# A residual network in float32 on one core: the gate and up products of the feed-forwards as two by two blocks with seven block products

## The chip, the cores and the metric

One Trainium2 chip, one of its eight cores. The metric is the time of one execution on the device in microseconds (us), the median over runs; lower is better.

## The reference, cut to what matters

Two blocks of transformer layers, one after the other, on a single sequence of 512 tokens with 1024 features. Each of the two blocks has two layers. Between the mixers (a recurrent one with attention and convolution, a gated linear attention, a sparse attention), which this change leaves alone, stand six feed-forwards with 2816 hidden features:

```python
def _swiglu(x, w_gate, w_up, w_down):
    return (jax.nn.silu(x @ w_gate) * (x @ w_up)) @ w_down
...
def conv_ffn(h, w_up, conv_w, conv_b, w_down):
    T = h.shape[1]
    a, b = jnp.split(h @ w_up, 2, axis=-1)
    a_pad = jnp.pad(a, ((0, 0), (CONV_WIDTH_2 - 1, 0), (0, 0)))
    a = sum(a_pad[:, j:j + T] * conv_w[j] for j in range(CONV_WIDTH_2)) + conv_b
    return (jax.nn.silu(a) * b) @ w_down
```

Four of the six are of the first kind (gu1 and gu2 in each layer of the first block, factor 0.5 on the sum), two of the second (gu3), with three taps over time on the gate. Each has an RMS norm of x ahead of it and a residual sum behind it.

## The kernel before, in words

All data lies features by tokens: x is 8 chunks of 128 features by 512 tokens and stays in SBUF for the whole execution. Weights come from HBM as tiles of 128 output features. A product is exact to nearly float32: weight and source are each split into a rounded part (`hi`, made by a Copy on ScalarE, ACT) and a rest (`lo`, made by a subtraction on VectorE, DVE), and each 128x128 block of weights costs three matmuls, hi by hi, hi by lo and lo by hi (lines 453 to 455), of 512 columns each.

`chain` (line 338) runs a row of products between two mixers. There are five chains; their products are of three kinds. A **gated** product makes 22 pairs of tiles, a gate tile and an up tile, each of 8 blocks, so 48 matmuls for a pair; `multiply_gate` (line 857) scales the two banks by the norm (`rstd`), `open_gate` (line 846) applies Silu, the two are multiplied and split again into `hid_hi` and `hid_lo`, the source of the next product. In gu3 three taps (lines 871 to 875) come between. A **residual** product (down: 8 tiles, each in two halves of 11 blocks; or the projection out of a mixer: 8 tiles of 8 blocks) adds its tile to x (`add_residual`, line 828), makes the gained source of the next product from it, and adds its squares to a sum for the next norm (`square_added`, line 820). A **projected** product writes its tiles for a mixer or, with 256 columns, projects the memory (source `mem`).

What orders the work: each engine has a list of its own, in order, and semaphores between them. In step i ScalarE rounds the weights of tile i+1 and then serves tile i; VectorE subtracts for tile i+1 (line 534) and then evicts tile i. SyncE loads weights into four slots in turn, a slot as soon as its last matmul is done. TensorE (PE) waits for `tile_split` (the rest of the weights is there), `bank_free` (the bank was read) and, in the first tile of a product, for each chunk of the source. The norm comes late: the sum of squares goes through one matmul by ones (line 463) within the first tile, and ScalarE makes Ln and Exp of it (lines 488, 490), each with an ACT_TABLE_LOAD. Middle tiles of gated and residual products run in loops of two or four, the rest is written out. GpSimd (POOL) works only in mixers and in the projection of the first block (`shift_tokens`, line 632).

## Time and profile before

| what | us |
|---|---|
| median of 3 runs | 3426.71 (3426.07 to 3429.78) |
| profiled execution, span from its first to its last instruction | 3422.6 |
| PE busy | 3326.1 |
| DVE busy | 1746.2 |
| ACT busy | 1271.6 |
| POOL busy | 334.0 |

The profile is of one execution of its own. Its own time is known by its span alone; the 4.1 us between the span and the median of the runs lie around the first and the last instruction, or in the spread of runs. Matmuls overlap: a matmul of 512 columns is listed with some 390 ns, while the next one starts long before that has passed. The pace of PE is therefore read from starts in the timeline and not from busy time.

### The profile page before, as it was taken

The numbers are of one execution on the slowest core, as the hardware profiler recorded it, in microseconds if no ns is written. First come the engines' busy times: TensorE is split into PE (matmuls) and PEld (weight loads), VectorE is DVE, ScalarE is ACT, GpSimd is POOL, SyncE is SP. The second block draws the span as 40 slices with busy tenths as digits, with TensorE's granted clock in tenths as the row PEclk, the third lists the DMA queues.
The fourth block names the chain that finished last, engine by engine and source line by source line (L and its number), as shares of the span: only waits on it lengthen the run. The fifth ranks groups of instructions, "written<-read, shape, count | busy, mean of one in ns | idle before, by whom it ended". The sixth has DMA issues, their size and how long they took to land. (4 is left out here: it accounts for less than half of the span.)

```text
span 3422.6 us, 52494 instructions
## 1 busy us (share of the span) xinstructions
PE 3326.1 (97%) x21166; PEld 2725.5 (80%) x21166; DVE 1746.2 (51%) x2634; ACT 1271.6 (37%) x1871; POOL 334.0 (10%) x277
## 2 busy tenths in 40 slices
PE   7999999899999999999999999989999998899998
PEld 5888879788888888878878888877888876678886
DVE  4444365564443444355474443456665354766652
ACT  3222356742223222245753232335233242643221
POOL 0000224500000000051610000010000001400000
PEclk9999999999999999999999999999999999999999
DMA  3233320033332223231013332322323241023232
GB/s 112 93 97 104 110 80 10 15 102 98 93 106 91 94 96 105 92 104 38 16 62 98 94 104 97 124 68 74 98 94 108 87 138 72 14 93 97 93 109 76
DMA packets 73608, 295.76 MB, mean 86 GB/s; under 512 B 8160, under 2 KB 9056, under 8 KB 72288
## 3 DMA queue, kind: packets, MB, share of 16 engines
q1 hardware_dynamic: 73440, 293.32, 26.1%
q8 instruction: 131, 2.15, 0.3%
q14 instruction: 37, 0.30, 0.0%
HBM read 291.19 MB, written 2.10 MB: 86 GB/s over the span
## 5 line engine op out<-in xcount | busy, mean ns | idle before, releaser
L453 PE MATMUL bank<-src_hi,tile_hi 128*128 128x512 f32 x2736 | 1078.7, 394 | 6.0 <-DVE tile_lo L534 4.7
L455 PE MATMUL bank<-src_hi,tile_lo 128*128 128x512 f32 x2736 | 1065.8, 390 | 0.0
L454 PE MATMUL bank<-src_lo,tile_hi 128*128 128x512 f32 x2736 | 1065.6, 389 | 0.0
L534 DVE TENSOR_TENSOR tile_lo<-raw_tiles,tile_hi 128x1024 fp32r<-128x1024 f32 (+1 forms) x486 | 625.2, 1311 | 75.6 <-ACT tile_hi L483 59.3
L453 PEld LDWEIGHTS bank<-src_hi,tile_hi 128*128 128x128 f32 x2736 | 514.2, 188 | 126.2 <-issue 12.5
L454 PEld LDWEIGHTS bank<-src_lo,tile_hi 128*128 128x128 f32 x2736 | 514.4, 188 | 111.7 <-issue 6.7
L455 PEld LDWEIGHTS bank<-src_hi,tile_lo 128*128 128x128 f32 x2736 | 514.3, 188 | 107.9
L483 ACT ACTIVATE tile_hi<-raw_tiles 128x1024 fp32r<-128x1024 f32 (+1 forms) x486 | 526.1, 1111 | 69.1 <-DMA raw_tiles<-in_b_in 34.3
L453 PE MATMUL bank<-hid_hi,tile_hi 128*128 128x512 f32 x1312 | 510.8, 389 | 0.2
L454 PE MATMUL bank<-hid_lo,tile_hi 128*128 128x512 f32 x1312 | 510.5, 389 | 0.0
L455 PE MATMUL bank<-hid_hi,tile_lo 128*128 128x512 f32 x1312 | 510.4, 389 | 0.0
L453 PEld LDWEIGHTS bank<-hid_hi,tile_hi 128*128 128x128 f32 x1312 | 246.3, 188 | 54.3 <-DVE tile_lo L534 3.5
L455 PEld LDWEIGHTS bank<-hid_hi,tile_lo 128*128 128x128 f32 x1312 | 246.3, 188 | 51.3
L454 PEld LDWEIGHTS bank<-hid_lo,tile_hi 128*128 128x128 f32 x1312 | 246.3, 188 | 51.1
L851 ACT ACTIVATE temps<-temps 128x512 f32<-128x512 f32 x88 | 55.8, 634 | 575.9 <-DVE temps L865 575.9
L865 DVE TENSOR_TENSOR temps<-bank,temps 128x512 f32<-128x512 f32 x88 | 60.8, 691 | 406.1 <-PE bank L455 406.1
L832 DVE SCALAR_TENSOR_TENSOR x_res<-bank,x_res 128x512 f32<-128x512 f32 (+1 forms) x80 | 55.3, 691 | 402.9 <-PE bank L455 402.9
L824 ACT ACTIVATE src_hi<-temps 128x512 fp32r<-128x512 f32 (+1 forms) x72 | 45.6, 634 | 543.3 <-DVE temps L836 543.3
L569 DVE TENSOR_TENSOR big<-bank,hspace 128x512 f32<-128x512 f32 x78 | 54.0, 692 | 201.2 <-PE bank L455 183.7
L880 DVE TENSOR_TENSOR hid_lo<-temps,hid_hi 128x512 f32 (+1 forms) x132 | 91.4, 693 | 120.2 <-ACT hid_hi L855 120.2
L853 ACT ACTIVATE temps<-temps,par 128x512 f32<-128x512 f32 x44 | 31.9, 725 | 288.8 <-DVE temps L875 288.8
L855 ACT ACTIVATE hid_hi<-temps 128x512 f32 (+1 forms) x132 | 83.6, 634 | 121.8 <-DVE temps L878 121.8
(343 smaller groups left out, 3170.7 us busy)
## 6 DMA issues: line engine op xcount, KB each, us to landing
raw_tiles<-in_gu SPq DMA_DIRECT2D x264, 512.0 KB, 3.5
raw_tiles<-in_down SPq DMA_DIRECT2D x96, 704.0 KB, 4.1
raw_tiles<-in_w_in SPq DMA_DIRECT2D x46, 512.0 KB, 3.5
raw_tiles<-in_a_in SPq DMA_DIRECT2D x17, 512.0 KB, 3.5
raw_tiles<-in_w_out SPq DMA_DIRECT2D x16, 512.0 KB, 3.5
raw_tiles<-in_w_mem SPq DMA_DIRECT2D x16, 512.0 KB, 3.5
masks<-in_masks SPq DMA_DIRECT2D x4, 1948.0 KB, 8.1
raw_tiles<-in_b_in SPq DMA_DIRECT2D x9, 512.0 KB, 3.6
```

The costliest lines, as they stand in the source:

```text
L453: nc.tensor.matmul(bank, wh, hi[:, kk, 0:p.n], start=(kk == 0), stop=False)
L454: nc.tensor.matmul(bank, wh, lo[:, kk, 0:p.n], start=False, stop=False)
L455: mm = nc.tensor.matmul(bank, wl, hi[:, kk, 0:p.n], start=False, stop=last and (p.kind == "gated" or s == p.h - 1))
L483: nc.scalar.activation(self.tile_hi[:, t, 0:kc * P], self.tile_raw[:, t, 0:kc * P], ACT.Copy).then_inc(hi_ready, 1)
L534: v.tensor_tensor(self.tile_lo[:, t, 0:kc * P], self.tile_raw[:, t, 0:kc * P], self.tile_hi[:, t, 0:kc * P].bitcast(F32), ALU.subtract).th ...
L569: v.tensor_tensor(p.dst[:, p.place(i), 0:p.n], p.banks_of(banks, k)[0], self.rstd_of(p), ALU.mult).then_inc(bank_free, 1)
L824: nc.scalar.activation(chunk(self.src_hi, i), self.temps[:, 4 + k % 2, :], ACT.Copy).then_inc(own["next_hi"], 1)
L832: v.scalar_tensor_tensor(chunk(self.x, i), p.banks_of(self.banks, k)[0], float(p.factor), chunk(self.x, i), ALU.mult, ALU.add).then_inc(ow ...
L851: nc.scalar.activation(one, one, ACT.Silu).then_inc(own["activated"], 1)
L855: nc.scalar.activation(chunk(self.hid_hi, i), prod, ACT.Copy).then_inc(own["hid_hi_ready"], 1)
L865: v.tensor_tensor(gate, bank[0], rstd, ALU.mult).then_inc(own["gate_ready"], 1)
L880: v.tensor_tensor(chunk(self.hid_lo, i), prod, chunk(self.hid_hi, i).bitcast(F32), ALU.subtract).then_inc(own["hid_ready"], 1)
```

## The change

A gate tile and an up tile are taken as one pair of 2 by 2 blocks: rows are the gate and the up tile, columns the first and the second four chunks of features; the source is split into two halves of features by two halves of tokens (256 columns, `HALF`). Seven block products in place of eight make the result, each of 4 blocks of weights by three matmuls of 256 columns, so 84 matmuls of 256 columns for 48 of 512. For that:

- POOL, which had nothing in gated stages, adds and subtracts four quarters of weights per pair (`add_weights`, 128x512 each). Three quarters of the four of a tile pair are used straight (1536 columns to split), the four sums (2048 columns, two halves of 1024) are split as well.
- The differences of the source are made where the source is made (`pair_source`): the source itself, where chunks of the first four hold, in place of their second token half, the difference of the two halves, and three further halves `turn_hi` and `turn_lo` (768 columns per pair of chunks). The chunks are taken in the order 0, 4, 1, 5, 2, 6, 3, 7.
- Two of the seven products go on in banks that already hold another one, after ScalarE (`keep_...`, four copies of 128x256) or VectorE (`first_half`, first instruction of `scale_gate`) read the bank: PE waits for `kept` ahead of the fourth product and for `read_out` ahead of the sixth and the seventh. Evictions are 256 columns wide. The rstd is applied to the gate only; the up half gets it in the down product (`by_rstd`: one more DVE multiplication of 128x512 per tile).
- A feed-forward is done in two parts, 11 pairs and a down product of 8 tiles of 11 blocks, then again, for room in SBUF. The second part uses the first one's norm.
- Slots for raw weights are 3 and no longer 4 (2048 columns each, one DMA of 1024 KB per pair), rounded weights have 2 places and no longer 4, so ScalarE's split of unit u waits for `unit_done` of unit u-2.
- No loops are left; all is written out.

Of the seven, the product of the first straight block stands first and that of the first sum second. The core of the diff:

```diff
+def feed_forward(up, down, layer, factor, next_gain, taps=None, tap_bias=None):
+    half = KF // 2
+    out = []
+    for part in range(2):
+        out.append(Product("gated", (up, layer * KF + part * half, KD), half, "x", same_norm=part == 1, offset=part * half, taps=taps, tap_bias=tap_bias))
+        out.append(Product("residual", (down, layer * 2 * KD + part, half), KD, "hid", stride=2, factor=factor, by_rstd=True,
+                           next_gain=next_gain if part else None, squared=part == 1))
...
-    SLOTS = 4
-    SLOT = 11 * P
...
+                            nc.tensor.matmul(bank, wh, hi, start=start and j == 0, stop=False, skip_group_check=True)
+                            nc.tensor.matmul(bank, wh, lo, start=False, stop=False, skip_group_check=True)
+                            mm = nc.tensor.matmul(bank, wl, hi, start=False, stop=(j == KD // 2 - 1), skip_group_check=True)
+                        return mm
+                    pe.wait_ge(tile_split, u + 1)
+                    product(first_bank, straight, 0, lambda j: source(j, 0), True, of=0).then_inc(multiplied, 1)
+                    pe.wait_ge(sum_split, 2 * n + 1)
+                    product(carried, combined, 0, lambda j: source(j, 1), True, of=0).then_inc(multiplied, 1)
+                    product(single[0], straight, 1, lambda j: source(4 + j, 0), True, of=1).then_inc(multiplied, 1)
+                    pe.wait_ge(kept, 4 * n + 2)
+                    product(carried, combined, 1, lambda j: source(4 + j, 1), False, of=1).then_inc(multiplied, 1)
+                    pe.wait_ge(sum_split, 2 * n + 2)
+                    product(first_bank, combined, 2, lambda j: turn(j, 0), False, turned=True).then_inc(multiplied, 1)
+                    if i == 0 and p.normed:
+                        sum_of_squares(p)
+                    pe.wait_ge(read_out, 2 * n + 1)
+                    product(single[1], straight, 2, lambda j: turn(j, 2), True, turned=True).then_inc(multiplied, 1)
+                    pe.wait_ge(read_out, 2 * n + 2)
+                    product(first_bank, combined, 3, lambda j: turn(j, 1), False, turned=True).then_inc(unit_done, 1)
+                for u, (p, i) in enumerate(units):
+                    if u >= 2:
+                        pe.wait_ge(bank_free, u - 1)
+                    if p.kind == "gated":
+                        pair(u, p, i)
                     else:
-                        repeat(pe, 1, p.m, 4, tile)
+                        tile(u, p, i)
+                    if i and p.heads:
+                        self.sum_heads(pe, own, p, i)
+                        self.prepare_sums(pe, own, i)
+                    if i and p.decays:
+                        self.decay_products(pe, own, p, i)
...
+                def split_hi(u):
+                    act.wait_ge(landed[u % R], 16 * (u // R + 1))
+                    if u >= 2:
+                        act.wait_ge(unit_done, u - 1)
+                    nc.scalar.activation(self.tile_hi[:, u % 2, 0:width(u)], self.tile_raw[:, u % R, 0:width(u)], ACT.Copy).then_inc(hi_ready, 1)
+                def split_sums_hi(u):
+                    n, slot = units[u][0].pairs + units[u][1], sum_slot(u)
+                    for half in range(2):
+                        act.wait_ge(added_up, 4 * n + 3 + half)
+                        at = slice(2 * half * QUARTER, 2 * (half + 1) * QUARTER)
+                        nc.scalar.activation(self.sum_hi[:, slot, at], self.sum_raw[:, slot, at], ACT.Copy).then_inc(sum_hi_ready, 1)
...
+                        if k == 0:
+                            split_hi(0)
+                for u, (p, i) in enumerate(units):
+                    if u < last:
+                        split_hi(u + 1)
+                    if p.kind == "gated":
+                        self.keep_first(act, own, u, p, i)
+                        if is_pair(u - 1):
+                            self.hidden_hi(act, own, *units[u - 1])
+                        self.keep_carried(act, own, u, p, i)
+                    elif is_pair(u - 1):
+                        self.hidden_hi(act, own, *units[u - 1])
+                    if is_pair(u + 1):
+                        split_sums_hi(u + 1)
+                    if p.kind == "gated":
+                        self.keep_late(act, own, u, p, i)
+                    if i == 0 and p.normed:
...
+                def split_lo(u):
+                    dve.wait_ge(hi_ready, u + 1)
+                    if is_pair(u):
+                        dve.wait_ge(added_up, 4 * (units[u][0].pairs + units[u][1] + 1))
+                    v.tensor_tensor(self.tile_lo[:, u % R, 0:width(u)], self.tile_raw[:, u % R, 0:width(u)],
...
+                    for k in range(KD):
+                        dve.wait_ge(src_hi_ready, k + 1)
+                        v.tensor_tensor(self.hid_lo[:, k, :], self.mix[:, k, :], self.hid_hi[:, k, :].bitcast(F32), ALU.subtract).then_inc(src_ready, 1)
+                        if k == 0:
+                            split_lo(0)
+                for u, (p, i) in enumerate(units):
+                    if is_pair(u - 1):
+                        self.multiply_gate(dve, own, u - 1, *units[u - 1])
+                    if u < last:
+                        split_lo(u + 1)
+                    if is_pair(u - 1):
+                        self.hidden_lo(dve, own, *units[u - 1])
+                    if p.kind == "gated":
+                        self.first_half(dve, own, u, p, i)
+                        split_sums_lo(u + 1, 0)
+                        split_sums_lo(u + 1, 1)
...
+    def add_weights(self, pool, own, landed, u, p, i):
+        g, n, R = self.nc.gpsimd, p.pairs + i, self.SLOTS
+        added_up = own["added_up"]
+        raw = lambda block: self.tile_raw[:, u % R, block * QUARTER:(block + 1) * QUARTER]
+        total = lambda block: self.sum_raw[:, n % 2, block * QUARTER:(block + 1) * QUARTER]
+        pool.wait_ge(landed, 16 * (u // R + 1))
+        if n >= 2:
+            pool.wait_ge(own["multiplied"], 6 * (n - 2) + 2)
+        g.tensor_tensor(total(0), raw(3), raw(2), ALU.add).then_inc(added_up, 1)
+        if n >= 2:
+            pool.wait_ge(own["multiplied"], 6 * (n - 2) + 5)
+        pool.wait_ge(added_up, 4 * n + 1)
+        g.tensor_tensor(total(2), total(0), raw(0), ALU.subtract).then_inc(added_up, 1)
+        pool.wait_ge(added_up, 4 * n + 2)
+        g.tensor_tensor(total(1), raw(1), total(2), ALU.subtract).then_inc(added_up, 1)
+        if n >= 2:
+            pool.wait_ge(own["unit_done"], self.unit_of_pair[n - 2] + 1)
+        g.tensor_tensor(total(3), raw(0), raw(3), ALU.subtract).then_inc(added_up, 1)
...
+    def keep_late(self, act, own, u, p, i):
+        n = p.pairs + i
+        _, carried, single = self.pair_banks(u)
+        for k, bank in enumerate((carried, single[1])):
+            act.wait_ge(own["multiplied"], 6 * n + 4 + 2 * k)
+            act.wait_ge(own["read_out"], 2 * n + 1 + k)
+            self.nc.scalar.activation(self.kept_halves(n)[0], bank, ACT.Copy).then_inc(own["kept"], 1)
...
+    def pair_source(self, dve, own, gain, k, fed, turns, between=None):
+        v, t, j = self.nc.vector, PAIRED[k], k // 2
+        early, late, raw = self.temps[:, 4, :], self.temps[:, 5, :], self.turns_raw
+        n, step = turns + j, own["turn_step"]
+        one, g = self.x[:, t, :], gain[:, t:t + 1]
+        if k % 2 == 0:
+            v.tensor_scalar(early[:, 0:HALF], one[:, 0:HALF], g, None, ALU.mult).then_inc(step, 1)
+            v.tensor_scalar(self.late_half, one[:, HALF:T], g, None, ALU.mult).then_inc(step, 1)
+            dve.wait_ge(step, 3 * n + 2)
+            v.tensor_tensor(early[:, HALF:T], self.late_half, early[:, 0:HALF], ALU.subtract).then_inc(own["next_ready"], 1)
+        else:
+            v.tensor_scalar(late, one, g, None, ALU.mult).then_inc(own["next_ready"], 1)
+            dve.wait_ge(own["next_ready"], fed + k + 1)
+            v.tensor_tensor(raw[:, 0:HALF], late[:, HALF:T], early[:, HALF:T], ALU.subtract).then_inc(step, 1)
+            v.tensor_tensor(raw[:, HALF:2 * HALF], late[:, HALF:T], self.late_half, ALU.subtract)
+        dve.wait_ge(own["next_hi"], fed + k + 1)
+        v.tensor_tensor(self.src_lo[:, t, :], self.temps[:, 4 + k % 2, :], self.src_hi[:, t, :].bitcast(F32), ALU.subtract).then_inc(own["src_ready"], 1)
+        if k % 2:
+            dve.wait_ge(step, 3 * n + 3)
+            v.tensor_tensor(raw[:, 2 * HALF:3 * HALF], late[:, 0:HALF], raw[:, 0:HALF], ALU.subtract).then_inc(own["turned"], 1)
+            if between is not None:
+                between()
+            dve.wait_ge(own["turn_hi_ready"], n + 1)
+            v.tensor_tensor(self.turn_lo[:, j, :], raw, self.turn_hi[:, j, :].bitcast(F32), ALU.subtract).then_inc(own["turn_ready"], 1)
...
+        dve.wait_ge(own["unit_done"], u + 1)
+        if p.by_rstd:
+            if p.added + i:
+                dve.wait_ge(own["x_added"], p.added + i)
+            v.tensor_tensor(levelled, bank[:, :], self.temps[:, 2, :], ALU.mult).then_inc(own["bank_free"], 1)
+            dve.wait_ge(own["bank_free"], u + 1)
+            v.scalar_tensor_tensor(one, levelled, float(p.factor), one, ALU.mult, ALU.add).then_inc(own["x_added"], 1)
+        else:
...
-            v.tensor_scalar(fresh, chunk(self.x, i), column(p.next_gain, i), None, ALU.mult).then_inc(own["next_ready"], 1)
-            dve.wait_ge(own["next_hi"], i + (at + 1))
-            v.tensor_tensor(chunk(self.src_lo, i), fresh, chunk(self.src_hi, i).bitcast(F32), ALU.subtract).then_inc(own["src_ready"], 1)
-        dve.wait_ge(own["x_squared"], i + (at + 1))
...
+        gate, raw, taps_done = self.temps[:, n % 2, :], self.gate_room[:, n % 2, :], own["taps_done"]
+        dve.wait_ge(own["multiplied"], 6 * n + 5)
+        dve.wait_ge(own["kept"], 4 * n + 3)
+        v.tensor_tensor(gate[:, HALF:T], self.pair_banks(u)[0], self.kept_halves(n)[0], ALU.add).then_inc(own["read_out"], 1)
+        if i == 0:
+            dve.wait_ge(own["rstd_ready"], p.rstds)
+            if p.taps is not None:
+                v.memset(self.gate_room[:, :, 0:2], 0.0).then_inc(taps_done, 1)
+        dve.wait_ge(own["read_out"], 2 * n + 2)
...
+    def multiply_gate(self, dve, own, u, p, i):
+        v, n = self.nc.vector, p.pairs + i
+        gate, prod = self.temps[:, n % 2, :], self.temps[:, 4 + n % 2, :]
+        first, early, late = self.pair_banks(u)[0], *self.kept_halves(n)
+        dve.wait_ge(own["unit_done"], u + 1)
+        dve.wait_ge(own["kept"], 4 * n + 4)
+        v.tensor_tensor(early, first, early, ALU.add).then_inc(own["up_made"], 1)
+        v.tensor_tensor(late, first, late, ALU.add).then_inc(own["bank_free"], 1)
+        dve.wait_ge(own["activated"], n + 1)
+        dve.wait_ge(own["up_made"], n + 1)
+        dve.wait_ge(own["bank_free"], u + 1)
         v.tensor_tensor(prod, prod, gate, ALU.mult).then_inc(own["prod_ready"], 1)
-        dve.wait_ge(own["hid_hi_ready"], i + (at + 1))
-        v.tensor_tensor(chunk(self.hid_lo, i), prod, chunk(self.hid_hi, i).bitcast(F32), ALU.subtract).then_inc(own["hid_ready"], 1)
...
-    return np.stack([tiles_of(a, KD), tiles_of(b, KD)], axis=1).reshape(-1, P, KD * P)
+    a, b = tiles_of(a, KD), tiles_of(b, KD)
+    return np.concatenate([a, b[:, :, QUARTER:], b[:, :, :QUARTER]], axis=2)
```

## Rows read from the trace of the kernel before

**Rows 1.** The page's busy time of each engine, share of the span and instructions.

```profile
PE 3326.1 (97%) x21166; PEld 2725.5 (80%) x21166; DVE 1746.2 (51%) x2634; ACT 1271.6 (37%) x1871; POOL 334.0 (10%) x277
```

**Rows 2.** Groups of instructions: count x, busy us, mean ns, idle before, releaser.

```profile
L453 PE MATMUL bank<-src_hi,tile_hi 128*128 128x512 f32 x2736 | 1078.7, 394 | 6.0 <-DVE tile_lo L534 4.7 <-DVE src_lo L550 1.3
```

**Rows 3.** Timeline of PE: start us, duration us; 512 columns, then 256.

```profile
999.81 0.39 PE L453 MATMUL bank<-hid_hi,tile_hi 128*128 128x512 f32 x1
...
1003.89 0.39 PE L453 MATMUL bank<-hid_hi,tile_hi 128*128 128x512 f32 x1
...
2251.77 0.28 PE L455 MATMUL bank<-mem_hi,tile_lo 128*128 128x256 f32 x1
...
2253.21 0.28 PE L455 MATMUL bank<-mem_hi,tile_lo 128*128 128x256 f32 x1
```

**Rows 4.** Timeline of DVE and ACT in three gate stages, start and duration us.

```profile
44.26 0.69 DVE L865 TENSOR_TENSOR temps<-bank,temps 128x512 f32<-128x512 f32 x1 [5.39 <-PE bank L455]
...
55.07 0.69 DVE L865 TENSOR_TENSOR temps<-bank,temps 128x512 f32<-128x512 f32 x1 [4.72 <-PE bank L455]
...
55.80 0.63 ACT L851 ACTIVATE temps<-temps 128x512 f32<-128x512 f32 x1 [6.78 <-DVE temps L865]
...
272.67 0.69 DVE L865 TENSOR_TENSOR temps<-bank,temps 128x512 f32<-128x512 f32 x1 [3.57 <-PE bank L455]
...
2412.71 0.69 DVE L868 TENSOR_TENSOR temps<-bank,temps 128x512 f32<-128x512 f32 x1 [1.59 <-PE bank L455]
...
2423.59 0.69 DVE L868 TENSOR_TENSOR temps<-bank,temps 128x512 f32<-128x512 f32 x1 [1.62 <-PE bank L455]
```

**Rows 5.** Groups on DVE by form.

```profile
L534 DVE TENSOR_TENSOR tile_lo<-raw_tiles,tile_hi 128x1024 fp32r<-128x1024 f32 x390 | 470.8, 1234 | 40.9 <-ACT tile_hi L483 25.1
L534 DVE TENSOR_TENSOR tile_lo<-raw_tiles,tile_hi 128x1408 fp32r<-128x1408 f32 x96 | 154.4, 1624 | 34.7 <-ACT tile_hi L483 34.1
...
L873 DVE SCALAR_TENSOR_TENSOR temps<-temps,par 128x512 f32<-128x512 f32 x44 | 33.0, 751 | 6.0 <-DVE temps L871 0.3
...
L871 DVE TENSOR_SCALAR temps<-temps,par 128x512 f32<-128x512 f32 x44 | 21.0, 477 | 0.0
...
L569 DVE TENSOR_TENSOR big<-bank,mem_temps 128x256 f32<-128x256 f32 x16 | 6.8, 423 | 18.7 <-PE bank L455 14.5 <-ACT mem_temps L490 4.1
```

**Rows 6.** Groups on ACT by form.

```profile
L483 ACT ACTIVATE tile_hi<-raw_tiles 128x1024 fp32r<-128x1024 f32 x390 | 394.9, 1047 | 49.3 <-DMA raw_tiles<-in_b_in 34.3 <-DMA raw_tiles<-in_w_mem 7.0 <-DMA raw_tiles<-in_gu 3.5
L483 ACT ACTIVATE tile_hi<-raw_tiles 128x1408 fp32r<-128x1408 f32 x96 | 131.2, 1375 | 19.9 <-DMA raw_tiles<-in_down 19.3
...
L853 ACT ACTIVATE temps<-temps,par 128x512 f32<-128x512 f32 x44 | 31.9, 725 | 288.8 <-DVE temps L875 288.8
...
L488 ACT ACT_TABLE_LOAD x12 | 15.4, 1283 | 0.2
...
L994 ACT ACTIVATE ring<-bank 128x256 f32<-128x256 f32 x14 | 5.3, 378 | 4.6 <-PE bank L970 4.6
```

**Rows 7.** Groups on POOL by form.

```profile
L641 POOL TENSOR_TENSOR ring<-big 128x512 f32<-128x512 f32 x20 | 28.7, 1437 | 17.0 <-DVE big L569 15.0 <-POOL big L636 0.3
```

**Rows 8.** Timeline of DVE: one sequence of five beside POOL, again without it.

```profile
440.61 0.78 DVE L741 SCALAR_TENSOR_TENSOR ring<-big,par,ring 128x512 f32<-128x512 f32 x1
...
444.38 1.21 DVE L534 TENSOR_TENSOR tile_lo<-raw_tiles,tile_hi 128x1024 fp32r<-128x1024 f32 x1
...
467.42 0.74 DVE L741 SCALAR_TENSOR_TENSOR ring<-big,par,ring 128x512 f32<-128x512 f32 x1
...
470.06 1.22 DVE L534 TENSOR_TENSOR tile_lo<-raw_tiles,tile_hi 128x1024 fp32r<-128x1024 f32 x1
```

**Rows 9.** Timeline of PE after a wait, then a window: busy us, PEclk third from right.

```profile
27.64 0.50 PE L453 MATMUL bank<-src_hi,tile_hi 128*128 128x512 f32 x1 [3.04 <-DVE tile_lo L534]
...
30.00:32.00 2.00, 2.00 (x5) 1.57 (x6) 1.96 (x4) 1.10 (x2) 0.00 (x0) 0.50 0.00 0
```

**Rows 10.** DMA issues: count, KB each, median us from issue to landing.

```profile
raw_tiles<-in_gu SPq DMA_DIRECT2D x264, 512.0 KB, 3.5
```

560 lines of the change are left out of this document (288 added, 272 removed).

## The prediction

> **What bounds the kernel now.** First the page's busy shares: PE is busy 97% of the span, DVE half of it, POOL a tenth [rows 1]. Then the groups of PE: the costliest sat idle 6 us in 2736 matmuls [rows 2], so in the products PE has no holes, and the other engines' work lies under it. Since matmuls overlap, their price is the distance of starts [rows 3]: 18 steps of 512 columns take 4.08 us, 0.2267 each; 12 steps of 256 columns, in the memory projection, take 1.44 us, 0.120 each. Half the columns cost 0.53 of the time, not half. A gate and up pair is 48 matmuls or 10.88 us, and that is the period seen: 20 pairs of the plain kind lie between 55.07 and 272.67, and one with taps between 2412.71 and 2423.59 [rows 4]. So the kernel is PE bound, and the change takes work from the bound engine and gives it to three others.
>
> **PE.** After: 84 matmuls of 256 columns, 84 x 0.120 = 10.08 us for a pair, 0.80 less than 10.88. If all 132 pairs kept that pace, 106 us would go. The down products keep their matmuls (16 tiles of 33 for 8 of 66). The question is what PE then waits for.
>
> **Plain pairs (88, gu1 and gu2).** DVE per pair: split of 1536 columns, 1.75 us carried on from 1.23 and 1.62 at 1024 and 1408; two of 1024, 2.47; four additions of 256 columns, 0.42 each; three of 512 (gate by rstd, product, rest), 0.69 each [rows 4, 5]. Sum 8.0 of 10.08 us. ACT: split 1.48 (likewise from 1.05 and 1.38), two of 1.05, four copies of 256 at 0.38, Silu and rounding at 0.63: 6.4 us [rows 4, 6]. POOL: four additions at 1.44, 5.8 us [rows 7]. Each fits. Of the waits inside a pair the tightest is that of the seventh product for `read_out`: its bank is full at 5 x 1.44 = 7.2 us, DVE sees it 0.3 later, adds in 0.42, and PE asks at 8.64. DVE has just finished the splits of the next sums by then (unit end 0.3, two additions 0.8, product 0.7, split 1.75, rest 0.7, then from the third product's end at 4.6: 0.42 and 2.4, so 7.4). Margin about 0.6 us. The fourth product's wait for `kept` has about 1.2. I take no wait: 88 x 0.80 = **-70 us**.
>
> **Pairs with taps (44, gu3).** The taps add 0.48 + 0.75 + 0.75 us to DVE [rows 5], and here it is a loop that counts: Silu of a pair (0.73) is followed on ACT by the split of the unit after next (1.48), on DVE by its lo part (1.75), the rest of the previous pair (0.69), the first half (0.42), both sum splits (2.47), the second half (0.42), gate by rstd (0.69), the three taps (1.98), and then the next Silu. That is 10.6 us; starts that overlap by some 0.08 and hops of 0.04 (55.76 to 55.80 in [rows 4]) leave 10.5. It exceeds PE's 10.08. And POOL disturbs it: five DVE instructions took from 440.61 to 445.59, 4.98 us, beside POOL and 3.86 without it [rows 8], 1.12 more. By that share four additions at 1.44 lengthen the loop by 5.8 x 1.12 / 4.98 = 1.3 us, to 11.8. So 44 x (11.8 - 10.88) = **+40 us**. Bounds: without disturbance 10.5, -17 us; with every addition wholly in the way (four uncontended ones of about 1.04, an estimate from the 0.69 of DVE and the mean 1.44 here) about 14.6, +165. I take the value of the row, since it has the same two engines and operand kinds. The Trainium skill (SBUF — State Buffer, section "SBUF: two separate sides") says that DVE instructions with two SBUF inputs and GpSimd instructions lock one shared port pair against each other for the whole instruction. The trace agrees that they disturb each other, with 1.12 us in five instructions; taken literally the rule gives the upper bound.
>
> **Heads of the feed-forwards.** Six times a part starts with a new norm, and there the lists of ACT and DVE are longer than PE's cover.
> - *Tiles of the projection ahead (4 times 8 tiles, 5.44 us of PE each).* In an odd step DVE now has: x 0.69, gain 0.48, two differences 0.76 (beside them ACT rounds), rest 0.69, third difference 0.42, ACT's turn split of 768 columns 0.83, its rest 0.97, squares 0.69, the next weights 1.23, and 0.3 to start, less overlaps 0.2: 6.9 us. Even steps fit. Tiles 1, 3, 5 hold PE 1.45 each, 4.4 a time, 17.4; at the down product ahead of layer two (7.48 us tiles) 1.6. **+19**.
> - *First pair.* Its weights and sums are split in the step of the last tile, which makes x late; then the turn split, the split of the following unit and the two copies stand ahead of the fourth product in ACT's list. From the last tile's end at 0: the pair's own split ends at 0.8, so PE waits 0.8, and wants the fourth product 4.3 later, at 5.1. DVE comes to the last tile only at 1.9 (after the splits) and has x, gain, rest and third difference at 4.9; ACT's turn split is done at 5.8, the split of 1.48 at 7.2, the copies at 7.9: 2.7 late. Behind the down product only the 2.7 are left: 4 x 3.5 + 2.7 = **+17**.
> - *Second pair.* From the end of the sixth product of the first pair: 0.3, copy 0.38, two table loads of 1.28 [rows 6] with Ln and Exp at 0.65 each (an estimate from the 0.63 and 0.73 of other activations), gate by rstd beside the next, table load 1.28 and Silu 0.63, split 1.48, copy, rounding, copy 1.3: 9.1 us. PE has four products or 5.76 us. Wait 3.3; with taps in place of the third table load 5.0: 4 x 3.3 + 2 x 5.0 = **+23**, of which 7 are in the taps' loop already: **-7**. Before, these steps hid under a spare pair of banks.
> - *Start of the first chain.* Source, differences and turns are made in one line before PE can go: an even chunk two gains of half a chunk at 0.3 (estimates from 0.48 for 512), 0.42, 0.63 and 0.69, 2.4 us; an odd one 0.48 + 0.76 + 0.69 + 0.42 + 0.83 + 0.97 = 4.1; 26 for the eight, and 4.4 for the first unit's splits between them. The line begins about 21.8 us, a landing of 3.5 and two splits of 1.05 and 1.23 ahead of the first matmul at 27.64 [rows 5, 6, 9, 10], so it ends at 52; ACT's next split and copies let the fourth product go at 53.5, and with the sum of squares the pair ends at 60, against 44 before [rows 4]. PE's clock falls meanwhile, for 3 to 4 us more. **+20**.
> - *Clock.* After a wait of 3.04 us and a second short one PE ran at half clock, 1.2 GHz, for some 6 us [rows 9], which costs 3. The waits of the second pairs are as long: five further ones at 3, **+15**; bounds 0 and 33 (all eleven).
> - *POOL beside the heads:* 1 us each, **+5**.
>
> **The rest.** Three slots: a DMA of 512 KB lands 3.5 us after its issue [rows 10]; in the memory projection a tile takes PE 24 x 0.120 = 2.9 us, and landing, split on ACT and DVE and the matmuls make 9.6 us for three slots, 3.2 each: 16 x 0.3, +4. Elsewhere a slot leads by two tiles of 5.4 us or more. In the down products DVE's list is 5.8 us of 7.48, and the first needs its last hidden chunk 6.8 us in, made by 4 to 6. Tail +1. **+5**. Loops gone: PE had no holes at their ends, nothing. Longer code: the written-out parts of before ran without holes, nothing; it is covered by the fetch ahead, at a pace here twice as fast for PE.
>
> **Sum.** -70 + 40 + 19 + 17 + 23 - 7 + 20 + 15 + 5 + 5 = +67 us on the profiled 3422.6, so 3489.6; the median stands 4.1 above the span: **3493 us**.
>
> **The rivals.**
> - *A, as summed:* 3493. For it: the in-order lists, and periods that leave DVE no room in gu3. Chance 0.40.
> - *B, POOL disturbs nothing:* gu3 at 10.5 and heads without it, 3493 - 57 - 5 = 3431. Against: [rows 8]. Chance 0.15.
> - *C, faster:* ACT and DVE run further ahead than my serial reading, so that the fourth product's `kept` is never late in steady pairs. Then gu3 runs at 10.08 (-76), the waits of first and second pairs halve (-20) and the clock stays up (-15), and with some of the start 3375. It decides if the gu3 period is under 10.4. For it: before, these engines were idle half the time. Chance 0.22.
> - *D, the margin of 0.6 in plain pairs is eaten by POOL:* a wait of 0.5 at the seventh product in each, 3493 + 44 = 3537. Chance 0.15.
> - *E, the port is fully exclusive:* gu3 at 14.6, 3493 + 123 = 3616. [Rows 8] show a fourth of that. Chance 0.06.
> - *F, seven for eight gives nothing:* the 256 column step is not 0.120 when the bank changes every 12 matmuls, but 0.1295, where a pair is 10.88 again: 3493 + 70 = 3563. Against: tile borders cost nothing in 20 pairs. Chance 0.02.
>
> **Numbers.** A measurement of this kernel can tell about 0.2%, 6.9 us, from no change. Faster: C and a little of B, 0.24. Within: most of B, 0.11. Slower: A, D, E, F and the rest of B, 0.65. The range takes A, B, D with the clock's bounds, and reaches into C: 3390 to 3560; A's own is 3455 to 3530.
>
> **What would show it.** Right: distance between gate instructions 10.1 us in gu1 and gu2, near 11.8 in gu3, with PE waiting there for `kept` copies of ACT; the longest waits of PE in the second pair behind each new norm, on ACT; DVE two-input instructions longer beside POOL; first pair ending near 60 us. Wrong: plain pairs over 10.3 (D), gu3 at 10.1 (C), PE holes in the middle of products without a releaser (fetch of code).

## The result and the profile after

The changed kernel takes **3639.7 us** (median of 4 runs, 3629.6 to 3642.9), the kernel before in the same comparison 3426.4: ratio 1.0615, 95% interval 1.0598 to 1.0632. Slower was forecast with 0.65, but at 3493 and at most 3560: 213 us were lost, not 67.

The page's busy time first, to be held against [rows 1]:

```profile
PE 3322.5 (91%) x25918; PEld 2932.1 (81%) x25918; DVE 2577.9 (71%) x3452; ACT 1652.1 (45%) x2555; POOL 1197.4 (33%) x805
```

PE fell from 97% to 91%: it waits now. DVE is busy for 832 us more; 338 of them are gone where POOL's additions are cut to 8 columns (2239.9 us, first experiment below), so 494 are added work and the rest is stretch. Who is waited for, in the view of PE's waits (in total, times, longest):

```profile
PE bank L476 <- ACT temps L909: 78.4, 39, 5.5
PE bank L476 <- DVE temps L1032: 60.0, 52, 2.7
PE bank L450 <- DVE tile_lo L583: 37.2, 23, 6.0
PE bank L476 <- issue: 19.4, 5, 4.5
PE bank L476 <- DVE tile_lo L583: 19.1, 1, 19.1
```

L909 is ACT's copy for the fourth product (`kept`), L1032 DVE's addition for the seventh (`read_out`). L583 is DVE's split of a tile, L590 that of the sums. The five waits put down to "issue" are waits for L583 too: they stand at the first matmul of five of the six first pairs behind a new norm, and each time PE starts 0.10 us after that pair's split has ended. The longest, PE and DVE:

```profile
2452.95 0.55 PE L476 MATMUL bank<-src_hi,tile_hi 128*128 128x256 f32 x1 [4.46 <-issue]
```

```profile
2450.03 2.82 DVE L583 TENSOR_TENSOR tile_lo<-raw_tiles,tile_hi 128x1536 fp32r<-128x1536 f32 x1
```

The DVE groups, by form, show how long its instructions became:

```profile
L590 DVE TENSOR_TENSOR sum_lo<-sum_raw,sum_hi 128x1024 fp32r<-128x1024 f32 x264 | 419.8, 1626 | 0.0
L583 DVE TENSOR_TENSOR tile_lo<-raw_tiles,tile_hi 128x1536 fp32r<-128x1536 f32 x132 | 258.7, 1960 | 44.4 <-ACT tile_hi L516 25.4 <-POOL sum_raw L898 18.9
...
L1063 DVE TENSOR_TENSOR temps<-temps 128x512 f32<-128x512 f32 x132 | 150.2, 1138 | 19.3 <-ACT temps L1014 2.3
...
L1047 DVE SCALAR_TENSOR_TENSOR temps<-temps,par 128x512 f32<-128x512 f32 x44 | 60.0, 1363 | 1.6
...
L1032 DVE TENSOR_TENSOR temps<-bank,temps 128x256 f32<-128x256 f32 x132 | 54.7, 414 | 32.5 <-PE bank L478 32.4
```

Shapes and operands of before took 1234 ns at 1024 columns and 751 for the tap [rows 5]; here 1626 and 1363. The instruction that reads one operand from a PSUM bank (L1032) is not longer: 414 against 423 for 256 columns [rows 5]. Two inputs in SBUF aren't the only form that grows: the first tap, L1045, reads one 128x512 operand from SBUF and takes 0.49 us alone, but 1.40 us in the mean in the 16 of its 44 executions that meet an addition of POOL.

The starts of L1032 are the pulse of the gate stages. Between one and the next lie 10.2 to 10.7 us in most plain pairs (10.08 forecast) and 13.7 to 14.2 in most pairs with taps (11.8 forecast). A whole span cut by the starts of this addition (its line number shifts in the experiments' kernels), in us (each of the 12 gate stages has 11 pairs, so 10 distances; the first one behind a new norm is counted apart; the rest is first pairs, down products, projections, attention):

```
                              span    76 plain  38 with taps  6 second pairs  rest
before (10.88 throughout)    3422.6    826.9      413.4          65.3         2117.0
changed                      3635.5    794.5      503.1          90.4         2247.5
changed, short additions     3420.4    765.9      388.2          95.1         2171.1
short only at stage starts   3568.0    787.6      504.1          97.5         2178.8
```

The last two lines are experiments below. The changed kernel gains 32 us in plain pairs, loses 90 in pairs with taps, 25 in second pairs and 130 in the rest (213 in all).

The DVE timeline of one steady pair with taps, and POOL's beside it (start, duration):

```profile
2540.98 1.32 DVE L1043 TENSOR_TENSOR temps<-temps 128x512 f32<-128x512 f32 x1
2542.33 0.49 DVE L1045 TENSOR_SCALAR temps<-temps,par 128x512 f32<-128x512 f32 x1
2542.86 1.76 DVE L1047 SCALAR_TENSOR_TENSOR temps<-temps,par 128x512 f32<-128x512 f32 x1
2544.66 0.75 DVE L1049 SCALAR_TENSOR_TENSOR temps<-temps,par 128x512 f32<-128x512 f32 x1
...
2546.20 0.69 DVE L1063 TENSOR_TENSOR temps<-temps 128x512 f32<-128x512 f32 x1
2547.57 2.77 DVE L583 TENSOR_TENSOR tile_lo<-raw_tiles,tile_hi 128x1536 fp32r<-128x1536 f32 x1 [0.68 <-ACT tile_hi L516]
2550.27 0.68 DVE L1073 TENSOR_TENSOR hid_lo<-temps,hid_hi 128x512 fp32r<-128x512 f32 x1
2550.87 0.41 DVE L1024 TENSOR_TENSOR temps<-bank,temps 128x256 f32<-128x256 f32 x1
2551.21 3.44 DVE L590 TENSOR_TENSOR sum_lo<-sum_raw,sum_hi 128x1024 fp32r<-128x1024 f32 x2
```

```profile
2539.61 2.14 POOL L895 TENSOR_TENSOR sum_raw<-raw_tiles,sum_raw 128x512 f32<-128x512 f32 x1
2542.78 1.30 POOL L898 TENSOR_TENSOR sum_raw<-raw_tiles 128x512 f32<-128x512 f32 x1 [1.03 <-PE bank L478]
2547.46 1.27 POOL L889 TENSOR_TENSOR sum_raw<-raw_tiles 128x512 f32<-128x512 f32 x1 [3.39 <-DMA raw_tiles<-in_gu]
2551.87 1.69 POOL L893 TENSOR_TENSOR sum_raw<-sum_raw,raw_tiles 128x512 f32<-128x512 f32 x1 [3.14 <-PE bank L478]
```

The pattern is plain once both engines are laid side by side. POOL's addition at 2542.78 (1.30 us) starts just ahead of the tap at 2542.86, which takes 1.76 instead of 0.75; the one at 2547.46 makes the split take 2.77 instead of 1.76; L1043 (1.32 for 0.69) waits for the rest of the addition from 2539.61, which had itself waited for DVE (2.14). DVE has no other holes than 0.68 for ACT. The period of 14.02 us is DVE's list and this 0.68, with POOL's four stops in it: 1.01 + 1.01 + 0.63, and 3.44 - 2.35 = 1.09 in the sums' splits (2.35 where nothing disturbs), 3.74 in all. Not every pair meets POOL alike, so 14.02 is one period and 13.24 the mean of the 38.

### The profile page after: what moved, and what is told of

Same layout as the page of the kernel before. It is cut to its first block and busy times, and to the rows that moved or that the text cites. A ratio compares the mean times of both kernels' runs of the same rounds, so it can differ in the third digit from the quotient of the medians.

```text
span 3635.5 us, 62294 instructions
## 1 busy us (share of the span) xinstructions
PE 3322.5 (91%) x25918; PEld 2932.1 (81%) x25918; DVE 2577.9 (71%) x3452; ACT 1652.1 (45%) x2555; POOL 1197.4 (33%) x805
## 5 line engine op out<-in xcount | busy, mean ns | idle before, releaser
L516 ACT ACTIVATE tile_hi<-raw_tiles 128x1536 fp32r<-128x1536 f32 (+2 forms) x354 | 459.3, 1297 | 468.4 <-PE bank L452 424.9
L583 DVE TENSOR_TENSOR tile_lo<-raw_tiles,tile_hi 128x1536 fp32r<-128x1536 f32 (+2 forms) x354 | 578.2, 1633 | 105.9 <-ACT tile_hi L516 84.8
L450 PE MATMUL bank<-hid_hi,tile_hi 128*128 128x512 f32 x1312 | 513.4, 391 | 22.7 <-DVE tile_lo L583 22.5
L590 DVE TENSOR_TENSOR sum_lo<-sum_raw,sum_hi 128x1024 fp32r<-128x1024 f32 x264 | 419.8, 1626 | 0.0
L476 PE MATMUL bank<-src_hi,sum_hi 128*128 128x256 f32 x1056 | 314.1, 297 | 78.6 <-ACT temps L909 78.4
L476 PE MATMUL bank<-turn_hi,sum_hi 128*128 128x256 f32 x1056 | 315.8, 299 | 61.7 <-DVE temps L1032 60.0
L476 PE MATMUL bank<-src_hi,tile_hi 128*128 128x256 f32 x1056 | 307.4, 291 | 48.0 <-issue 19.4
L478 PE MATMUL bank<-src_hi,sum_lo 128*128 128x256 f32 x1056 | 309.5, 293 | 0.0
L477 PE MATMUL bank<-src_lo,sum_hi 128*128 128x256 f32 x1056 | 309.4, 293 | 0.0
L477 PE MATMUL bank<-turn_lo,sum_hi 128*128 128x256 f32 x1056 | 306.3, 290 | 0.0
L477 PE MATMUL bank<-src_lo,tile_hi 128*128 128x256 f32 x1056 | 306.1, 290 | 0.0
```

The lines of the kernel that those rows point to most:

```text
L450: nc.tensor.matmul(bank, wh, hi[:, c, 0:p.n], start=(c == 0), stop=False)
L476: nc.tensor.matmul(bank, wh, hi, start=start and j == 0, stop=False, skip_group_check=True)
L477: nc.tensor.matmul(bank, wh, lo, start=False, stop=False, skip_group_check=True)
L478: mm = nc.tensor.matmul(bank, wl, hi, start=False, stop=(j == KD // 2 - 1), skip_group_check=True)
L516: nc.scalar.activation(self.tile_hi[:, u % 2, 0:width(u)], self.tile_raw[:, u % R, 0:width(u)], ACT.Copy).then_inc(hi_ready, 1)
L583: v.tensor_tensor(self.tile_lo[:, u % R, 0:width(u)], self.tile_raw[:, u % R, 0:width(u)], self.tile_hi[:, u % 2, 0:width(u)].bitcast(F32) ...
```

## The experiments

Theory P: POOL's additions stop DVE, DVE sets the pace. Theory Q: the steps of the loop are long by themselves. A "head" is the start of a gate stage; a "junction" is the distance from the last pair of one stage to the first of the next.

### Additions of 8 columns

```
-raw   = lambda block: self.tile_raw[:, u % R, block * QUARTER:(block + 1) * QUARTER]
+raw   = lambda block: self.tile_raw[:, u % R, block * QUARTER:block * QUARTER + 8]
```

and `total` alike.

> The changed kernel, with GpSimd's four additions of weights per pair cut from 512 to 8 columns; the splits of the sums read a constant, so the sums are left out of the result. All other instructions, waits and matmuls stand. Theory P (each of GpSimd's additions stops VectorE's instructions with two inputs in SBUF for nearly its whole 0.96 us, and VectorE is in the loop that sets the pace): the period of a pair with taps falls from 14.1 us to 10.2 to 10.6 us, that of a plain pair from 10.5 to 10.1, L590 from 1.63 us to 1.23, and the time from 3640 to 3430 to 3450 us. Theory Q (the loop is long by its own steps, waits and semaphores, and GpSimd has little to do with it): the pair with taps stays over 13 us and the time over 3600 us.

Measured: **3421.5 us**, ratio 0.9981 (0.9968 to 0.9994) to before: 218 us less than the changed kernel's 3639.7. The starts of L1032 in a plain stage and in one with taps:

```profile
102.89 0.42 DVE L1032 TENSOR_TENSOR temps<-bank,temps 128x256 f32<-128x256 f32 x1 [0.18 <-PE bank L478]
...
112.97 0.42 DVE L1032 TENSOR_TENSOR temps<-bank,temps 128x256 f32<-128x256 f32 x1 [0.18 <-PE bank L478]
...
2432.66 0.42 DVE L1032 TENSOR_TENSOR temps<-bank,temps 128x256 f32<-128x256 f32 x1
...
2442.95 0.41 DVE L1032 TENSOR_TENSOR temps<-bank,temps 128x256 f32<-128x256 f32 x1
```

10.08 us and 10.29 us. P holds: POOL's share of the loss is all of it, 215 us of span. It also bounds this form of the change: with the additions nearly free, and the sums left out of the result, it gains 0.2%.

### Two of four additions

```
-g.tensor_tensor(total(0), raw(3), raw(2), ALU.add)
+g.tensor_tensor(whole_total(0), whole(3), whole(2), ALU.add)
...
-g.tensor_tensor(total(3), raw(0), raw(3), ALU.subtract)
+g.tensor_tensor(whole_total(3), whole(0), whole(3), ALU.subtract)
```

> The kernel of the shortened additions, with the first and the fourth addition at full 512 columns again (the second and third stay at 8; the sums' splits read a constant, so the sums are left out of the result). If each of GpSimd's additions costs VectorE nearly 0.96 us where VectorE is the bound: pairs with taps 10.29 + 2 x 0.96 = 12.2 us (11.9 to 12.4), plain pairs 10.1 to 10.2, time 3421 + 40 x 1.9 + a few = 3500 us (3490 to 3515). If only the additions that wait for the one before them hurt, or a shared limit is passed only with four: pairs with taps under 11.3 us and time under 3465 us.

Measured: **3518.1 us**, ratio 1.0265 (1.0245 to 1.0286).

```profile
2466.70 0.41 DVE L1034 TENSOR_TENSOR temps<-bank,temps 128x256 f32<-128x256 f32 x1
...
2479.01 0.41 DVE L1034 TENSOR_TENSOR temps<-bank,temps 128x256 f32<-128x256 f32 x1
```

12.31 us with two, 10.29 with none, 14.02 with four in the pair shown above: 1.01 us for each of the first two and 0.86 for each of the other two (0.82 and 0.69 by the means 10.22, 11.86 and 13.24 of the 38 distances). The price goes roughly by the number of additions. The two that were left do not wait for another addition, and they cost no less than the others: the chain of dependences is out, and so is a limit that only four pass.

### Taps left out

```
-return feed_forward("gu3", "down3", layer, 1.0, next_gain, taps, self.p2("cb", layer * KF, KF))
+return feed_forward("gu3", "down3", layer, 1.0, next_gain)
```

> The changed kernel, with the convolution taps and their bias left out of the 44 pairs of gu3 in each part of the third network (they become plain pairs; GpSimd's additions stay). Theory P with the taps' loop: the 14.1 us come from stretch on a loop that the taps make long, so these pairs fall to the plain pairs' 10.5 us and the time to 3640 - 44 x 3.6 = 3480 us (3465 to 3500). Rival (the pairs of the third network are slow for another reason, their weights' transfers or the late place in the program): they stay over 12 us and the time over 3550 us.

Measured: **3530.5 us**, ratio 1.0294 (1.0260 to 1.0329). The distances of these pairs fell to a mean of 10.45, as said, so the taps' work and POOL's stops are together needed for 14 us. The total was missed because I reckoned with 14.1 and 44 pairs; the 38 distances have a mean of 13.24 (the last two of a stage, beside which POOL has little or nothing left to add, come mostly at 9.6 to 12.8). 38 x (13.24 - 10.45) = 106 is what came (109 measured).

### The additions on VectorE

```
-g, n, R = self.nc.gpsimd, p.pairs + i, self.SLOTS
+g, n, R = self.nc.vector, p.pairs + i, self.SLOTS
...
+if is_pair(u + 1):
+    self.add_weights(dve, own, landed[(u + 1) % R], u + 1, *units[u + 1])
 if u < last:
     split_lo(u + 1)
```

> The changed kernel, with the four additions of weights per pair moved from GpSimd to VectorE, ahead of its split of the next tile. Theory P: VectorE does each in some 0.69 us (its own two-input instruction of 512 columns undisturbed) and nothing stops it any more, so 2.8 us of additions stand where 3.85 us of stretch stood: pairs with taps 12.1 to 13.1 us instead of 14.1, plain pairs 10.1 to 10.6, time 3550 to 3600 us. Theory Q: GpSimd's additions ran beside VectorE at no price, so 2.8 us are put on top of VectorE's work: pairs with taps near 16.5 us, time over 3720 us.

Measured: **3631.3 us**, ratio 1.0588 (1.0550 to 1.0626): better than with POOL by 8 us only, and both expectations missed it. Q is out (3720). The pairs with taps came as P said, at 12.44 us; the plain ones at 11.50 instead of 10.1 to 10.6. Seven pairs with taps and four plain ones in the view by windows (DVE busy is the third figure behind the stretch):

```profile
2531.18:2618.20 87.02, 75.89 (x588) 71.63 (x588) 83.41 (x120) 41.63 (x63) 0.00 (x0) 1.00 0.24 85
100.00:146.00 46.00, 42.35 (x337) 40.72 (x337) 40.11 (x57) 24.60 (x37) 0.00 (x0) 1.00 0.26 92
```

With taps DVE is busy for 11.9 of 12.43 us: nearly full. In plain pairs it is busy for only 10.0 of 11.5, and yet it sets the pace, by its order. The view of PE's waits (L1033 is here what L1032 is above):

```profile
PE bank L474 <- DVE temps L1033: 106.0, 120, 0.9
```

The four additions stand in DVE's list between the end of a pair and what frees the bank for the next one's seventh product, and PE waits there in 120 of the 132 pairs. POOL's additions cost 0.4 us of a plain pair (10.45 for 10.08), DVE's own, of 0.69 each, cost 1.4; in pairs with taps it is 3.0 in the mean on POOL and 1.9 on DVE. That POOL's stops had fallen partly where DVE waited or read PSUM fits this, but wasn't tested. So the cheaper place differs by stage.

```
-if p.kind == "gated":
+if p.kind == "gated" and p.taps is None:
     self.add_weights(pool, nc.gpsimd, own, landed[u % R], u, p, i)
...
+if is_pair(u + 1) and units[u + 1][0].taps is not None:
+    self.add_weights(dve, nc.vector, own, landed[(u + 1) % R], u + 1, *units[u + 1])
```

> The changed kernel, with the additions of weights moved to VectorE in the 44 pairs with taps alone; in the 88 plain pairs they stay on GpSimd. The two measured placings are put together: plain pairs as with GpSimd (10.4 to 10.6 us), pairs with taps as with VectorE (12.44 us), so 3640 - 40 x (14.0 - 12.44) = 3577 us (3565 to 3595). If the two placings were not additive (something of one stage carried into the next), the time would lie outside.

Measured: **3590.7 us**, ratio 1.0479 (1.0462 to 1.0497), within the range given, 14 over its value. The pairs with taps are at 12.44 nearly throughout, the plain ones at 10.49 in the mean: in the stages the two placings add up. The value itself is met with some luck. By the means, 13.24 and now 12.15, the 38 distances gave 42 us and not the 62 reckoned with 14.0 and 40 pairs; 14 more came back in the rest of the span (2233.9 against 2247.5), which had not been forecast.

### Additions beside the kernel before

Four additions per pair on spare rows, started at the end of each gate part:

```
+for _ in range(4):
+    pool.wait_ge(own["dummy"], done)
+    nc.gpsimd.tensor_tensor(spare[:, 0, :], spare[:, 1, :], spare[:, 1, :], ALU.add)...
```

> The kernel before, with four additions of 128x512 by GpSimd on spare memory in each gate pair (nothing waits for them inside the gate stages; the result is unchanged). Theory P: VectorE's two-input instructions in SBUF are longer there too, by near 1 us for each addition of 1.3 us that meets them (L590 or its counterpart from 1.23 us to 1.5 or more in the mean), but VectorE was busy for only some half of the span and has room, so the time stays within 0.5% of 3427 us. Rival (GpSimd's additions also take memory bandwidth from TensorE or from the transfers): the matmuls' pitch of 0.2267 us grows, or the time by over 1%.

Measured: **3431.8 us**, ratio 1.0008 (0.9997 to 1.0019). POOL and DVE in one pair of it:

```profile
157.07 4.96 POOL L440 TENSOR_TENSOR spare_rows<-spare_rows 128x512 f32<-128x512 f32 x4 [5.92 <-PE bank L469]
```

```profile
155.42 2.36 DVE L550 TENSOR_TENSOR tile_lo<-raw_tiles,tile_hi 128x1024 fp32r<-128x1024 f32 x2
162.47 0.69 DVE L883 TENSOR_TENSOR temps<-bank,temps 128x512 f32<-128x512 f32 x1 [4.69 <-PE bank L469]
```

It tells less than hoped: the additions fell partly into DVE's hole of 4.7 us, and the splits grew to 1.40 us in the mean, not 1.5. What it does show is that 528 additions on POOL cost the whole kernel 0.1%, within the noise: the rival, a time longer by over 1% or a wider pitch of the matmuls, is out (18 of them, from 149.80 to 153.66 us, keep 0.227). Splits that meet POOL take 1.60 us in the mean (187 of 390), the others 1.22, and the time doesn't move: the conflict is between DVE and POOL, and costs only where DVE sets the pace.

### The starts of the stages

POOL costs 76 us in the rest of the span as well (2247.5 against 2171.1). At the second part of the first network of the changed kernel, POOL's and DVE's timelines:

```profile
231.94 2.19 POOL L889 TENSOR_TENSOR sum_raw<-raw_tiles 128x512 f32<-128x512 f32 x1 [1.96 <-DMA raw_tiles<-in_gu]
...
237.23 2.27 POOL L898 TENSOR_TENSOR sum_raw<-raw_tiles 128x512 f32<-128x512 f32 x1
```

```profile
239.61 2.77 DVE L583 TENSOR_TENSOR tile_lo<-raw_tiles,tile_hi 128x1536 fp32r<-128x1536 f32 x1 [1.25 <-POOL sum_raw L898]
242.31 0.41 DVE L1024 TENSOR_TENSOR temps<-bank,temps 128x256 f32<-128x256 f32 x1
242.64 4.16 DVE L590 TENSOR_TENSOR sum_lo<-sum_raw,sum_hi 128x1024 fp32r<-128x1024 f32 x2
246.73 0.41 DVE L1032 TENSOR_TENSOR temps<-bank,temps 128x256 f32<-128x256 f32 x1
```

The second tile lands at 231.9, its four additions take 7.6 us, and only then may its split overwrite it. DVE stands there, although what frees the first pair's bank (L1024, L1032) is next in its list: L1032 comes 12.7 us behind the pair's first matmul (234.03); with short additions that is 7.4 (225.91 to 233.3).

```
+size = 8 if i < 2 else QUARTER
-raw = lambda block: self.tile_raw[:, u % R, block * QUARTER:(block + 1) * QUARTER]
+raw = lambda block: self.tile_raw[:, u % R, block * QUARTER:block * QUARTER + size]
```

> The changed kernel, with GpSimd's additions cut to 8 columns in the first two pairs of each of the 12 gate stages alone (24 of 132; the sums' splits of these pairs read a constant, so their sums are left out of the result). Between the stages the changed kernel loses 76 us against the kernel with all additions short (the sum of the 12 junctions, 5 to 8 us each). Theory: that is GpSimd's eight additions for a stage's first two pairs, which run in one chain of 6 to 8 us a pair behind the landing of the tiles, while VectorE stands at the split of the second tile until all four are done (L583 behind L898) and with it the additions that free the first pair's bank. Then the time falls by 70 to 85 us, to 3555 to 3570, and the junction of two parts from 75.2 to 70 us. Rival (the junctions are long by VectorE's stretch in the middle of a stage or by the code's length): less than 30 us.

Measured: **3573.0 us**, ratio 1.0432 (1.0411 to 1.0453), 67 less than the changed kernel and 3 above the range given. The rest of the span fell by 69 us to 2178.8, of the 76 to be explained; plain pairs fell by 7, second pairs grew by 7, pairs with taps by 1. The junction shown fell from 75.2 to 70.8. The place is right: most of the 76 are the eight additions at the start of each stage.

> The changed kernel, full result, with the lists of the first pair of each gate stage in another order: VectorE makes both halves of the gate from the banks before the splits of the second tile, ScalarE makes its late copies before the splits of the second tile's sums. Theory: VectorE no longer stands at L583 behind GpSimd's chain while TensorE's bank is full, but the second pair's splits end 2 us later; 1 to 3 us of each junction come back: 3640 - 12 to 36 us = 3604 to 3628. Rival (the wait only moves from the first pair's banks to the second pair's splits): no change within 8 us.

```
+if p.kind == "gated" and i == 0:
+    self.first_half(dve, own, u, p, i)
+    self.second_half(dve, own, u, p, i)
+    split_lo(u + 1)
+    split_sums_lo(u + 1, 0)
+    split_sums_lo(u + 1, 1)
+    self.scale_gate(dve, own, u, p, i)
+    continue
```

Measured: **3646.8 us**, ratio 1.0648 (1.0631 to 1.0666); the rival. The rest fell by 46 us, and the distances behind it grew by 55: 18 plain, 14 with taps, 23 second pairs. The rival is right that the wait moves to the second pair, though not that it is for its splits: there PE waits 3 us in all. It waits for ACT's copy for the fourth product (L921, the former L909). Waits of the whole span, and ACT in one second pair:

```profile
PE bank L476 <- ACT temps L921: 116.6, 44, 7.1
```

```profile
251.45 0.63 ACT L1026 ACTIVATE temps<-temps 128x512 f32<-128x512 f32 x1 [4.57 <-DVE temps L1057]
...
254.15 0.37 ACT L921 ACTIVATE temps<-bank 128x256 f32<-128x256 f32 x1
```

DVE's scaling of the first gate (L1057) now stands behind the splits, ACT's Silu (L1026) waits 4.6 us for it, and the copy stands behind the Silu. In the 12 second pairs PE waits 58 us for the copy, 22 in the changed kernel.

With VectorE's additions in the pairs with taps as well (both edits shown above):

> The order of the first pair's lists together with VectorE's additions in the pairs with taps (full result): the best version that the findings give without leaving work out. The two are independent, so 3591 less what the order alone gave (12 to 36 us): 3555 to 3579 us, still slower than the kernel before by 4%. Rival: with VectorE's additions ahead of the split in the pairs with taps the order brings nothing there, and only the plain networks' 8 junctions gain: 3575 to 3585.

Measured: **3590.6 us**, ratio 1.0475 (1.0458 to 1.0492), the same as without the order. The best version with the full result that I found is 4.8% behind the kernel before.

### The second pair

```
+if p.kind == "gated":
+    nc.scalar.activation(rstd, banks[7][:, 0:p.n], ACT.Copy, scale=0.0).then_inc(logged, 1)
+    act.wait_ge(logged, p.rstds)
+    nc.scalar.activation(rstd, rstd, ACT.Copy, scale=0.0).then_inc(rstd_ready, 1)
+    return
```

> The kernel of the shortened additions, in which ScalarE's logarithm and exponential of the norm are copies scaled by zero in the gate stages (the norm, the networks' results and the sums are left out of the result). If the long distance to the second pair (14.8 to 16.6 us instead of 10.1 to 10.3, six times) comes from ScalarE's chain of norm and table loads, of which two or three loads of 1.28 us vanish: the second pair comes after 11 to 13.5 us, time 3421 - 15 to 25 = 3395 to 3406 us. Rival (the second pair waits for VectorE's other work or for the turned source): the time changes by under 6 us.

Measured: **3397.5 us**, ratio 0.9913 (0.9894 to 0.9933), 24 less than with the norm. ACT's timeline that it removes, in the kernel with short additions:

```profile
2387.12 1.28 ACT L528 ACT_TABLE_LOAD   x1
2388.41 0.69 ACT L528 ACTIVATE temps<-bank,const 128x512 f32<-128x512 f32 x1
2389.12 1.28 ACT L530 ACT_TABLE_LOAD   x1
2390.41 0.63 ACT L530 ACTIVATE temps<-temps 128x512 f32<-128x512 f32 x1
2391.06 1.28 ACT L1017 ACT_TABLE_LOAD   x1
...
2394.53 1.47 ACT L516 ACTIVATE tile_hi<-raw_tiles 128x1536 fp32r<-128x1536 f32 x1
...
2396.69 0.37 ACT L909 ACTIVATE temps<-bank 128x256 f32<-128x256 f32 x1
```

The copy L909 that the fourth product of the second pair waits for stands behind all of it. The six distances sum to 95.1 us with the norm and 72.5 without.

### The order of the first two products

```
-pe.wait_ge(tile_split, u + 1)
-product(first_bank, straight, 0, ...)
 pe.wait_ge(sum_split, 2 * n + 1)
 product(carried, combined, 0, ...)
+pe.wait_ge(tile_split, u + 1)
+product(first_bank, straight, 0, ...)
```

> The changed kernel with the first two block products of a pair in the other order (the first sum's product ahead of the first straight one), and with them ScalarE's two waits. Theory: inside a stage both splits are ready a pair ahead, so the order costs nothing there; at the six first pairs TensorE waits up to 2.4 us longer for the sum's split. Time within 0.2% of the changed kernel, at most 15 us longer. Rival (the order matters in every pair, through ScalarE's copies that it makes ready): 0.3 us or more per pair, 40 us or more.

Measured: **3641.9 us** (3638.6 to 3648.9), ratio 1.0633 (1.0616 to 1.0651) against 1.0615 (1.0598 to 1.0632): no difference that can be told. Inside a stage both splits are ready, whichever product is first. At the heads they aren't, as was expected: the waits for the first matmul of a stage, again listed as "issue", grew from 19.4 us (5 waits) to 28.0 (6), and now end 0.10 us after the sum's split (L590); the one at the start of the first chain grew from 19.1 to 20.4. These 10 us lie within the spread of the runs.

## Why the prediction was wrong

The direction held, with a chance of 0.65; the size failed, by 147 us (3639.7 against 3493).

- **PE's pace: right.** 84 steps of 0.120 make 10.08 us, and with short additions the plain pairs keep that to the hundredth. What the seven products can give PE is what was said.
- **Pairs with taps, the loop without POOL: right.** 10.5 forecast, 10.29 measured.
- **POOL's disturbance there: the step that failed.** I turned the 1.12 us in [rows 8] into a share of the time (22%) and applied it to POOL's 5.8 us: 1.3. The middle of that stretch should have been read instruction by instruction. DVE and POOL in the kernel before:

```profile
441.42 1.41 DVE L743 SCALAR_TENSOR_TENSOR big<-mix,big 128x512 f32<-128x512 f32 x1
442.76 0.68 DVE L744 TENSOR_TENSOR ring<-ring,mix 128x512 f32<-128x512 f32 x1
443.36 1.09 DVE L746 SCALAR_TENSOR_TENSOR mix<-big,par 128x512 f32<-128x512 f32 x1
```

```profile
440.98 1.31 POOL L641 TENSOR_TENSOR ring<-big 128x512 f32<-128x512 f32 x1
442.39 2.40 POOL L643 TENSOR_SCALAR ring<-ring,par 128x512 f32<-128x512 f32 x1
```

  One two-input addition of POOL (440.98) meets L743 and adds 0.72 to its 0.69; another 0.34 is L746, beside a one-input instruction of POOL, while L744, beside the same one, keeps its 0.68. The stretch held one addition, not 22% of something, and it started 0.44 ahead of L743: a meeting from the start costs about 1. Four additions a pair make about 4 us, and measured are 3.73 (14.02 - 10.29). I had that case as rival E (14.6 us, chance 0.06). The forecast had 38 distances at 11.8 = 448 us, measured are 503: **55** of the 147.
- **Plain pairs: the margin did not hold.** I took no wait; rival D, with a wait of 0.5 at the seventh product, had nearly the right size (mean 10.45, +0.37) and the right place: between PE's starts 0.28 us stand ahead of the seventh product in the mean and nothing ahead of the others, since L1032 comes late on a DVE that POOL stops for some 2.3 us in a pair (busy 9.9 of 10.5 us against 7.6 with short additions). **28** us.
- **POOL beside the heads: forecast 5, measured 76.** This is the second step that failed. I charged 1 us of stretch and did not follow the added wait: the split of the second tile waits for all four of its additions, behind a landing, with DVE's urgent additions queued behind it. The first pair's own split is late as well, which makes the 19 us listed as "issue"; with short additions they are 1.3. **71** us.
- **Heads without POOL: right in sum.** Rest and second pairs together grew by 84 us in the kernel with short additions (54 + 30), against 92 forecast without POOL; the terms for the projection's tiles, the slots and the tail weren't measured one by one. The first pair ended near 59.4 us (60 said), in the changed kernel at 65.8. The second pair's chain on ACT is confirmed in size: with short additions PE's starts leave 22.5 us ahead of the fourth product in the six second pairs, 23 were said, and the slower steps behind these waits add some 9. The clock's +15: over windows of 10 us, one minus the granted clock times PE's busy time sums to 16 us before, 34 with short additions (+18), 80 in the changed kernel. How much of the last costs time isn't shown; where DVE sets the pace a slower PE may cost nothing.
- 55 + 28 + 71 is 154; the other terms were together some 8 too high. Rival B (POOL disturbs nothing) said 3431, and the kernel in which it hardly can takes 3421.5: the sum of all terms but POOL's was sound to 10 us.

The Trainium skill (SBUF — State Buffer, section "SBUF: two separate sides") states that a DVE instruction with two SBUF inputs and a GpSimd one that reads SBUF exclude each other for the whole instruction, whichever comes first. The runs agree in kind for POOL's additions: DVE's instructions are 1.01 us longer behind an addition that takes 1.30 and began 0.1 ahead, POOL's are longer behind DVE's (2.14), and those of DVE with a PSUM operand are not longer. L744 beside L643 above, two inputs in SBUF and not longer, doesn't agree. I had quoted the rule and let a badly read row outweigh it.

What stays open: why one instruction of DVE beside POOL's TENSOR_SCALAR is longer and the next is not, and what the clock costs by itself, which no run measures.

## What to carry to other kernels

An instruction moved to GpSimd beside a busy VectorE isn't off VectorE's list: here each 128x512 addition cost about 1 us there where VectorE set the pace, more than the 0.69 of doing it on VectorE, and was cheap (0.1 us) in the plain pairs, where VectorE had room. Estimate such a disturbance per instruction met, with both timelines side by side, never as a share of a stretch. And when a change takes 7% off the bound engine and gives the next one 28% more work, 48% with its stops, add up that engine's list with the stops first: it can be the new bound. A wait that the profile puts down to issue is worth a look at what the other engines finished just before it ended.

## What the runs showed of the hardware that was not expected

- Four additions of 1.30 us on POOL, 5.2 in all, cost DVE 3.7 us of a pair where all four meet it. It goes both ways: POOL's four additions rose to means of 1.45 to 1.85 us. DVE's TENSOR_SCALAR with one SBUF input is hit as well, 0.49 to 1.40 us, while ACT's copy of a bank beside POOL stays at 0.385 us.
- PE's 256-column step stayed at 0.120 us through changes of bank every 12 matmuls.
